# Attention with two score buffers in PSUM instead of three

**Profile.** One profiled execution on the slowest core, in us unless ns is written; L12 is line 12 of the kernel. 1 busy time (PEld: TensorE's weight loads), 2 busy tenths in 40 slices (PEclk: granted clock), 3 DMA queues, 4 the chain that ended last, 5 costly groups with the idle time before them and its releaser, 6 DMA issues.

```text
span 876.7 us, 11359 instructions; the slowest of 8 cores (869.9 to 876.7 us)
## 1 busy us (share of the span) xinstructions
PE 791.8 (90%) x3567; PEld 360.6 (41%) x3567; DVE 451.8 (52%) x477; ACT 418.9 (48%) x507; POOL 138.5 (16%) x99
## 2 busy tenths in 40 slices
PE   4988398857999999999999699999799999999991
PEld 4987143312333333333333244444344444444440
DVE  0004378497354554554554436445834465656676
ACT  1025015412999999999999342232122212222221
POOL 1120200000000000000000123324600123233146
PEclk9999699968999999999999799999999999999996
DMA  8990536400000000000000465654230022212223
GB/s 231 337 320 28 171 113 164 145 0 1 13 13 18 19 13 19 19 13 19 19 13 19 156 211 192 209 171 173 72 120 1 25 91 78 73 72 73 78 90 122
DMA packets 22858, 81.39 MB, mean 93 GB/s; under 512 B 3472, under 2 KB 3472, under 8 KB 21520
## 3 DMA queue, kind: packets, MB, share of 16 engines
q1 hardware_dynamic: 22800, 80.65, 28.5%
HBM read 65.70 MB, written 8.39 MB: 85 GB/s over the span
## 4 chain that ended last, share of the span: by engine, by line
PE 50%; ACT 26%; DMA 7%; issue 7%; DVE 6%; POOL 2%; SPq 1%; ACTq 1%; DVEq 0%; POOLq 0%
ACT pt L663 24%; PE pbd L214 15%; PE pbd L933 13%; PE pbd L940 6%; PE pbd L952 5%; DMA xs<-x 3%; PE modps L297 2%; PE pbk L214 2%; DMA wa<-w_ada 2%; DMA wukv_st<-w_ukv 1%; DMA wuq_st<-w_uq 1%; PE pbk L464 1%; DVE rsq L617 1%; PE pbk L473 1%; DVE v L824 1%
## 5 line engine op out<-in xcount | busy, mean ns | idle before, releaser
L663 ACT ACTIVATE pt<-Sps 128x1024 bf16<-128x1024 f32 x288 | 264.4, 1345 | 1.7 <-PE Sps L675 1.7
L675 PE MATMUL Sps<-qT,kT 128*128 128x512 bf16 x576 | 173.2, 383 | 4.2 <-DVE qT L626 4.2
L691 PE MATMUL accp<-pt,Vaug 128*128 128x512 bf16 x576 | 171.9, 379 | 1.5 <-ACT pt L663 1.5
L704 DVE RECIPROCAL rden<-accp 64x512 f32<-64x512 f32 x32 | 107.4, 3355 | 106.3 <-PE accp L691 106.3
L214 PE MATMUL pbd<-hxT,wbf 128*128 128x512 bf16 x640 | 141.1, 384 | 6.9 <-DVE attT L709 6.9
L933 PE MATMUL pbd<-hxT,wgt 128*128 128x512 bf16 x512 | 117.2, 382 | 4.9 <-DVE ycv L835 4.9
L214 PEld LDWEIGHTS pbd<-hxT,wbf 128*128 128x128 bf16 x640 | 63.3, 99 | 84.6 <-issue 10.9
L675 PEld LDWEIGHTS Sps<-qT,kT 128*128 128x128 bf16 x576 | 55.7, 97 | 74.7 <-issue 7.4
L691 PEld LDWEIGHTS accp<-pt,Vaug 128*128 128x128 bf16 x576 | 37.8, 97 | 105.2 <-issue 104.4
L933 PEld LDWEIGHTS pbd<-hxT,wgt 128*128 128x128 bf16 x512 | 50.4, 99 | 66.6 <-issue 7.3
L914 ACT ACTIVATE sgc<-pbd 128x512 f32<-128x512 f32 x32 | 19.1, 597 | 102.8 <-PE pbd L933 101.1
(11 more groups left out here) (99 smaller groups left out, 737.8 us busy)
## 6 DMA issues: line engine op xcount, KB each, us to landing
wst<-w_blk SPq DMA_DIRECT2D x41, 512.0 KB, 4.6
wa<-w_ada SPq DMA_DIRECT2D x8, 1024.0 KB, 9.5
xs<-x SPq DMA_DIRECT2D x16, 512.0 KB, 9.5
wst<-x SPq DMA_DIRECT2D x16, 512.0 KB, 3.3
out<-rr SPq DMA_DIRECT2D x16, 512.0 KB, 2.7
wag<-w_ada SPq DMA_DIRECT2D x8, 512.0 KB, 4.3
rdsw<-rden SPq DMA_DIRECT2D x32, 128.0 KB, 2.2
wst<-w_o SPq DMA_DIRECT2D x8, 512.0 KB, 4.2
```

What stands on the lines that cost most here:

```text
L663: act.activation(out=pt[i % 4][:], in_=Sps[i % 3][:], func=AF.Exp, scale=SM_SCALE).then_inc(s_exp, 1)
L675: ins = pe.matmul(Sps[i % 3][:, j * 512:(j + 1) * 512], lhsT=kT[h][:, kt * 128:(kt + 1) * 128], rhs=qT[h][:, qc * 512:(qc + 1) * 512], sta ...
L691: ins = pe.matmul(accp[:, hh * 512:(hh + 1) * 512], lhsT=Vaug[:, kt, vbase:vbase + 128], rhs=pt[i % 4][:, j * 512:(j + 1) * 512], start=(k ...
L704: dve.reciprocal(out=rden[r][drow, :], in_=acc[drow, :]).then_inc(s_ad, 1)
```

**Old kernel.**

- time before, median of 3: 879.93 us (879.8 to 882.18)
- time of the profiled execution: 877.79 us
- span of its slowest core: 876.7 us
- TensorE matmul busy: 791.8 us, 90%
- ScalarE busy: 418.9 us, 48%
- VectorE busy: 451.8 us, 52%
- attention: first score matmul to last result: 213.0 to 488.8 us
- ScalarE's exponentials in it: 264.4 us in 288 instructions
- share of the chain that ended last held by the exponentials: 24%

**Computes.**

```python
def _mla_attend(qn, qr, kn, kr, v):
    scale = (QK_NOPE + QK_ROPE) ** -0.5
    s = jnp.einsum('bqhd,bkhd->bhqk', qn, kn) + jnp.einsum('bqhd,bkd->bhqk', qr, kr)
    p = jax.nn.softmax(s.astype(jnp.float32) * scale, axis=-1).astype(v.dtype)
    return jnp.einsum('bhqk,bkhd->bqhd', p, v)

# in the layer: keys and values of context and latents are joined first
att_x = _mla_attend_blocked(qn_x, qr_x, kn_all, kr_all, v_all)
y_x = _mixer_out(px, att_x, conv_w, w_out_conv, w_out_mla, w_o)
x_new = _layer_norm(DEEPNORM_ALPHA * x + gate_x[:, None, :] * y_x, ln_g, ln_b)
```

**Patch.** The list of score buffers has two entries instead of three. The scores of a step go into buffer i % 2, so they wait for the exponential two steps back instead of three. The issue order on every engine is as before, and the two banks that come free are used by nothing.

```diff
-        Sps = [ps(sa, "Sps%d" % i, [128, 1024]) for i in range(3)]
+        Sps = [ps(sa, "Sps%d" % i, [128, 1024]) for i in range(2)]
...
-                act.activation(out=pt[i % 4][:], in_=Sps[i % 3][:], func=AF.Exp, scale=SM_SCALE).then_inc(s_exp, 1)
+                act.activation(out=pt[i % 4][:], in_=Sps[i % 2][:], func=AF.Exp, scale=SM_SCALE).then_inc(s_exp, 1)
...
-                if i >= 3:
-                    pe.wait_ge(s_exp, i - 2)
+                if i >= 2:
+                    pe.wait_ge(s_exp, i - 1)
                 for j in range(2):
                     kt = 2 * ktp + j
-                    ins = pe.matmul(Sps[i % 3][:, j * 512:(j + 1) * 512], lhsT=kT[h][:, kt * 128:(kt + 1) * 128],
+                    ins = pe.matmul(Sps[i % 2][:, j * 512:(j + 1) * 512], lhsT=kT[h][:, kt * 128:(kt + 1) * 128],
                                     rhs=qT[h][:, qc * 512:(qc + 1) * 512], start=True, stop=True)
```

**Estimate beforehand.** ScalarE was taken to set the pace, its slack vanishing by a hair: 2 to 11 us over 288 steps and about 0.85 us at the start, together about 6 us more, giving 886 us, range 880 to 897.

**After the run.** Change in run time: +1.2%.

With two score buffers the kernel takes 889.94 us (median of three runs, 889.91 to 891.88 us), against 879.87 us before: 1.0117 times as long, 95% interval 1.0089 to 1.0145. The profiled execution took 889.91 us, and the median span of its eight cores moved from 873.8 to 884.6 us.

A forecast was written before the change was run, and what follows sets the result against it.

The forecast's parts named there:

- the start: Attention's first steps: third pair of scores no longer made ahead during the table load, about 0.85 us before the first product with V.
- a loop over two steps: Attention, ScalarE and TensorE: exponential, 0.14 us, score matmuls, 0.10 to 0.16 us; 1.85 to 1.91 us, costing 2 to 11 us.
- ScalarE's own step: Exponentials in attention: each further one adds about 0.917 us, 1.834 us for two steps.
- the time from the score pair's end to the exponential: Link between TensorE's score matmuls and ScalarE's next exponential: 0.10 us at the start to 0.16 us at the end.
- Everything behind attention: The kernel after attention: claimed untouched, moving by the same amount as attention.
- The strongest way to the other side: Attention: matmuls' modelled ends tens of ns late, two steps within 1.834 us; about 881 us, no change (chance of same 0.26).

**Why the prediction was right, and where its size was off.**

The main cause: the new wait closes a loop of latencies. A step is one exponential of 128 x 1024 on ScalarE, the pair of score matmuls before it and two products with the values behind it on TensorE. With two buffers the scores of step i+2 must wait for the exponential of step i; the exponential of i+2 must wait for those scores. Exponential 1.02 us, 0.14 us until TensorE starts, 0.59 us for the score pair, 0.16 us until ScalarE starts: 1.91 us for two steps, 0.955 us a step, where ScalarE alone needs 0.917 us. Over 288 steps that is 11 us. Attention became 12.4 us longer (275.1 to 287.6 us, medians of the cores) and the kernel 10.1 us slower (879.87 to 889.94). That 11 stands close to 10.1 is in part luck: attention lost 1.4 us more than the loop explains (late steps and the start, below), and what follows it took some 2 us less. With three buffers and only the wait moved the kernel takes 891.16 us, so it is the order, not the reuse of banks.

- That the change is slower because a loop over two steps exceeds twice ScalarE's own step: right in the mechanism and in each link. Leaving 128 of 1,024 columns out of each exponential took 15.2 us off the attention of the two-buffer kernel, half of the 30 us (0.104 us times 288) by which ScalarE's own work became shorter. Adding 0.23 us to the release of a buffer made attention 30.4 us longer with two buffers and cost nothing with three (879.20 us). ScalarE's own step was given as 0.917 us; the rows named for it give 0.915, and 278 steps of the trace before give 0.917.
- The loop was forecast at 1.85 to 1.91 us, 2 to 11 us in all, and the forecast of 886 us put in about 6 us for everything together; the measured 889.94 us lies 4 us above it, inside the stated range of 880 to 897 us. The mis-sized term is the time from the score pair's end to the exponential: 0.10 to 0.16 us was put in, and 0.16 us is what the steady steps pay. The 0.10 us came from attention's first steps, at TensorE's low clock, where the pair itself is shown as 1.06 us; the changed kernel shows 0.10 us there too (on core 0 a pair ends at 219.27 and its exponential starts at 219.37). So the gap as it is shown is smaller at the lower clock. That the modelled end of a matmul lies off by another amount there would explain it; no run tests that. The right reading stood in the steady stretch of the trace before. The Trainium skill, in "Perfetto Trace Analysis", section "Tensor Engine Instruction (MATMUL, LD_WEIGHTS)", says that the profiler estimates a matmul's end from the instruction's size and an SBUF delay, and that the acknowledgement and the semaphore come after it; the 0.16 us here lies where that page puts them, though no run here separates the parts.
- A term was missing: with no slack left in the loop, a late step is not made good any more. With two buffers four steps of the 288, the same on all eight cores, take about 1.2 us and so add 1.0 us; with three buffers the same steps took 0.917 us. What makes them late is open.
- The start was to cost 0.85 us, as the third score pair can no longer be made ahead. Counted from the first score matmul, the fifth exponential began after 7.57 us with three buffers and after 8.41 us with two (medians of the cores): 0.84 us, as forecast. The next steps made good more than half of it: at the end of the tenth exponential 0.5 us is left (13.65 and 14.18 us), of which the slower steps of the loop make 0.2. On core 3 nothing was left by the sixth (212.99 to 221.93 before; 211.50 to about 220.4 after, 8.9 us in both): there the granted clock rose from 1.2 to 2.4 GHz sooner, its mean over the first 10 us being 0.57 before and 0.66 after.
- Everything behind attention was to move by the same amount. It gave back about 2 us: from the start of attention's last result to the end, the median core took 388.5 us before and 386.2 us after. Single cores lie from 385.3 to 388.9 us before and from 385.7 to 388.7 after, most of them near 388.5 before and near 386 after; with three buffers and the moved wait, four of the eight cores lie near each. So it is not shown that the change itself makes this difference. On core 3 part of it is the clock behind the barrier. Before, core 3 (us, busy time and instructions of PE first; the clock is the third number from the right):

```profile
489.00:491.00 2.00, 1.95 (x5) 0.74 (x6) 0.00 (x0) 0.00 (x0) 0.05 (x2) 0.50 0.49 82
491.00:493.00 2.00, 2.00 (x6) 0.76 (x5) 0.00 (x0) 0.00 (x0) 0.00 (x0) 0.50 0.61 197
493.00:495.00 2.00, 2.00 (x7) 0.70 (x5) 0.00 (x0) 1.90 (x2) 0.00 (x0) 0.58 0.88 262
```

After, core 3, from the same point of the program:

```profile
499.30:501.30 2.00, 1.92 (x5) 0.73 (x6) 0.00 (x0) 0.00 (x0) 0.08 (x2) 0.50 0.52 35
501.30:503.30 2.00, 2.00 (x8) 0.78 (x7) 0.00 (x0) 0.00 (x0) 0.00 (x0) 0.80 0.80 313
503.30:505.30 2.00, 2.00 (x11) 0.94 (x10) 0.00 (x0) 1.41 (x2) 0.15 (x1) 1.00 1.02 418
```

In these 6 us TensorE did 18 matmuls before and 24 after, since the level of 2.4 GHz was granted some 3 us sooner; six matmuls at 0.213 us are 1.3 us. In both traces TensorE had idled about 6.85 us at the barrier just before. Why the clock came back sooner, and where the rest of the difference lies, was not tried.

- The strongest way to the other side was that the modelled ends of matmuls lie late, so that the loop still closes within twice ScalarE's own step, 1.834 us. It did not happen: score pairs of one buffer follow each other every 1.91 us.
- One trap was not foreseen: the chain of waits after the change gives TensorE's two attention lines 15% and 13% and ScalarE's exponentials only 3%, which reads as a kernel bound by TensorE. Shortening ScalarE's work alone took 15.2 us off attention, with the matmuls untouched. In a closed loop each link is on the path; the chain view names whichever link it happens to follow.

**What to carry to other kernels.**

When a buffer is taken away, write down the loop that the shorter ring closes: consumer's latency, signal, producer's latency, signal, divided by the number of buffers, and compare it with the busiest engine's own step. The division was measured here for two buffers alone. An engine shown as busy throughout can still be paced by such a loop: with two buffers a shorter instruction then gained half of its saving, while a latency in a loop with room to spare (0.23 us, three buffers) was free. Take each link from steady steps at the clock that rules there, never from the first ones.

**What the runs showed of the hardware.**

An exponential of 128 x 1024 lasts 1.02 us by itself, but back to back they follow every 0.917 us, an overlap of about 0.10 us. The Trainium skill, in "ScalarE: Activation LUTs", section "What ACT_TABLE_LOAD costs", states an overlap of about 93 ns between such instructions, and the trace agrees. When its scores are ready early, an exponential is shown with 1.43 us (the median before, at a distance of 0.917 us), so a longer shown duration here meant a faster kernel. Sending a release through a 0.10 us instruction on GpSimd instead of directly added 0.23 us (0.37 against 0.14 us, from the exponential's shown end to the start of the matmul).
